# The feed-forward down products: seven instead of six row block pairs for both column chunks, four of them by seven products

### Which function is being tuned?

```python
def swiglu(x, w_gate, w_up, w_down):
    return (jax.nn.silu(x @ w_gate) * (x @ w_up)) @ w_down
...
for i in range(DEPTH_2):      
    ...
    x = layer_norm(ALPHA * x + mix.astype(x.dtype), ln_mix_g[i], ln_mix_b[i])
    x = layer_norm(ALPHA * x + swiglu(x, w_ffn_gate[i], w_ffn_up[i], w_ffn_down[i]), ln_ffn_g[i], ln_ffn_b[i])
    gate = jax.nn.sigmoid(x @ w_ple_gate[i] + b_ple_gate[i])
    x = x + (p[i] @ w_ple[i]) * gate
```

### What does the change do?

In both layers pair 6 joins the pairs that are done for both chunks together, and it is one of those done by seven products: four such pairs (2, 3, 5, 6) of seven. Each chunk then has four units left. All four of chunk 1 are done with the token tiles apart, and the transposes of the first tile stand after three units of the second tile. ScalarE's high halves ahead of the layer norm follow from the new numbers. The token sums of pair 6 are made with the others.

```diff
--- before.py
+++ after.py
@@ -61,8 +61,8 @@
 STEP = {"T": UK, "F": UK, "B": 2 * UK}
 
 
-MIXED = {"f2": 13, "fd0": 6, "fd1": 6}
-SUMS = {"f2": (2, 4, 5, 7, 9, 10, 12), "fd0": (2, 3, 5), "fd1": (2, 3, 5)}
+MIXED = {"f2": 13, "fd0": 7, "fd1": 7}
+SUMS = {"f2": (2, 4, 5, 7, 9, 10, 12), "fd0": (2, 3, 5, 6), "fd1": (2, 3, 5, 6)}
 SUM_FIRST = {"f2": 0, "fd0": len(SUMS["f2"]), "fd1": len(SUMS["f2"]) + len(SUMS["fd0"])}
 
 
@@ -1100,7 +1100,7 @@
                     fn(Hhi[:, 2 * c:2 * c + 2, :], hm, ACT.Copy).then_inc(S["h_hi"], 1)
                 high_halves(landed(f"fd{i}_0") + AHEAD)
                 down = landed(f"fd{i}_1")
-                high_halves(down - APART - 1 + SPLIT)
+                high_halves(down - KF2 // UK + MIXED[f"fd{i}"] + SPLIT)
                 logs()
                 layer_norm(2 * i + 1, 0)
                 high_halves(down - 2 + AHEAD)
@@ -2921,9 +2921,9 @@
                     product(f"fu{i}_{c}", XThi, XTlo)
 
                 mixed_pairs(f"fd{i}", Hhi, Hlo, lambda p: (S["h_lo"], n * i + p + 1))
-                product(f"fd{i}_1", Hhi, Hlo, MIXED[f"fd{i}"], KF2 // UK - APART - 1)
-                tiles_apart(f"fd{i}_1", Hhi, Hlo, True, {(1, APART): lambda: turn_tile(b_turn, 2 * i + 1, 0)},
-                            APART + 1)
+                tail = KF2 // UK - MIXED[f"fd{i}"]
+                tiles_apart(f"fd{i}_1", Hhi, Hlo, True, {(1, tail - 1): lambda: turn_tile(b_turn, 2 * i + 1, 0)},
+                            tail)
 
                 def second_tile():
                     turn_half(b_turn, 2 * i + 1, 1, 0)
```

### Where does the old version spend its time?

One profiled execution on the slowest core, in us unless ns is written; L12 is line 12 of the kernel. 1 busy time (PEld: TensorE's weight loads), 2 busy tenths in 40 slices (PEclk: granted clock), 3 DMA queues, 4 the chain that ended last, 5 costly groups with the idle time before them and its releaser, 6 DMA issues.

```text
span 1212.5 us, 18519 instructions
## 1 busy us (share of the span) xinstructions
PE 1205.2 (99%) x7370; PEld 1044.1 (86%) x7370; DVE 663.8 (55%) x1148; ACT 679.1 (56%) x913; POOL 862.3 (71%) x373
## 2 busy tenths in 40 slices
PE   9999999999999999999999999999999999999998
PEld 8987888888888888899999888888789878888877
DVE  6847546331346689556662345437653673544855
ACT  6873757655476655446544454445456666444543
POOL 7977468649978800968589788882877548998194
PEclk9999999999999999999999999999999999999999
DMA  9756355537656656746466766664658445676572
GB/s 302 214 159 174 108 154 157 156 90 223 209 156 192 192 171 210 212 131 191 122 184 216 252 192 190 191 191 156 219 157 281 132 120 169 191 201 187 161 219 70
DMA packets 147772, 218.32 MB, mean 180 GB/s; under 512 B 9392, under 2 KB 79591, under 8 KB 147687
## 3 DMA queue, kind: packets, MB, share of 16 engines
q1 hardware_dynamic: 144295, 209.92, 57.3%
q10 hardware_dynamic: 3392, 7.23, 1.7%
HBM read 216.08 MB, written 1.05 MB: 179 GB/s over the span
## 4 chain that ended last, share of the span: by engine, by line
PE 93%; POOL 4%; DVE 2%; ACT 1%; DMA 0%; issue 0%; SPq 0%; DVEq 0%; ACTq 0%
PE acc L2280 18%; PE acc L2287 9%; PE acc L2317 8%; PE acc L2319 8%; PE acc L2318 8%; PE pm L2333 5%; POOL wlo L640 4%; PE acc L2324 4%; PE acc L2326 4%; PE acc L2327 4%; PE acc L2751 2%; PE acc L2753 2%; PE acc L2752 2%; PE acc L2246 2%; PE acc L2247 2%; PE acc L2248 2%
## 5 line engine op out<-in xcount | busy, mean ns | idle before, releaser
L640 POOL TENSOR_TENSOR wlo<-raw,whi 128x1024 fp32r<-128x1024 f32 (+4 forms) x366 | 857.0, 2371 | 337.8 <-ACT whi L654 228.1
L654 ACT ACTIVATE whi<-raw 128x1024 fp32r<-128x1024 f32 (+4 forms) x404 | 403.4, 1022 | 211.7 <-PE acc L2287 53.8
L2280 PE MATMUL acc<-XT,whi 128*128 128x512 f32 x960 | 229.9, 391 | 0.2 <-DVE XT L1224 0.2
L2280 PEld LDWEIGHTS acc<-XT,whi 128*128 128x128 f32 x960 | 176.2, 188 | 35.1 <-issue 0.6
L2287 PEld LDWEIGHTS acc<-XT,wlo 128*128 128x128 f32 x960 | 123.3, 191 | 4.8
L2287 PE MATMUL acc<-XT,wlo 128*128 128x256 f32 x960 | 124.8, 283 | 0.0
L2317 PE MATMUL acc<-whi,XT 128*128 128x512 f32 (+4 forms) x296 | 112.6, 380 | 0.1
L2324 PE MATMUL acc<-XT,whi 128*128 128x256 f32 x392 | 111.9, 285 | 0.0
L2326 PE MATMUL acc<-XT,whi 128*128 128x256 f32 x392 | 110.9, 283 | 0.0
L2327 PE MATMUL acc<-XT,wlo 128*128 128x256 f32 x392 | 110.9, 283 | 0.0
L2319 PE MATMUL acc<-whi,XT 128*128 128x512 f32 (+4 forms) x296 | 110.0, 372 | 0.0
(11 more groups left out here) (537 smaller groups left out, 2279.1 us busy)
## 6 DMA issues: line engine op xcount, KB each, us to landing
raw<-in_w_in SPq DMA_DIRECT2D x68, 512.0 KB, 3.9
raw<-in_w_ff SPq DMA_DIRECT2D x64, 512.0 KB, 3.7
raw<-in_w_gate SPq DMA_DIRECT2D x44, 512.0 KB, 4.1
raw<-in_w_up SPq DMA_DIRECT2D x44, 512.0 KB, 3.9
raw<-in_w_down SPq DMA_DIRECT2D x44, 512.0 KB, 3.9
raw<-in_w_in_mix SPq DMA_DIRECT2D x36, 512.0 KB, 4.2
raw<-in_w_branch SPq DMA_DIRECT2D x16, 512.0 KB, 3.8
raw<-in_w_out_mix SPq DMA_DIRECT2D x16, 512.0 KB, 3.6
```

What stands on the lines that cost most here:

```text
L640: nc.gpsimd.tensor_tensor(piece(wlo, u), piece(raw, u), piece(whi, u).bitcast(F32), ALU.subtract).then_inc(S["w_lo"], 1)
L654: return nc.scalar.activation(out_, in_, func, **k)
L2280: T.matmul(acc[:, n % 2, f, :], piece(whi, u)[:, i, f * P:(f + 1) * P], XT[:, :, k, :], start=k == 0, stop=False)
```

### How long did it take before?

| what | value |
|---|---|
| time, median of 3 (lowest, highest) | 1214.76 us (1214.69, 1214.79) |
| the profiled execution: its time, its span | 1214.64 us, 1212.5 us |
| TensorE matmul busy | 1205.2 us, 99% of the span |
| VectorE, ScalarE, GpSimd busy | 663.8, 679.1, 862.3 us |
| chain that ended last: TensorE, GpSimd, VectorE | 93%, 4%, 2% |
| DMA | 218.32 MB, mean 180 GB/s |

### What was predicted before the run?

TensorE, running almost without a gap, was taken to set the end: -0.7 - 0.4 + 1.6 + 1.4 = +1.9 us a layer, +3.8 us for both, a little taken off: 1218.2 us, range 1215.2 to 1219.8 us.

### Did it help?

Run time stayed within half a per cent, up by 0.29%.

The changed kernel takes 1217.88 us (median of 8 runs), the kernel before 1214.72 us beside it: ratio 1.0029, 95% interval 1.002 to 1.0037. The change costs 3.2 us. The profiled execution took 1217.83 us with a span of 1216.0 us, 3.5 us more than before. The granted clock is 1.0, full speed, in both.

The account below looks back on a forecast made before the run.

Parts of the forecast that it names:

- two new waits in each layer: Down product, each layer: TensorE waits for VectorE's sum lows, 1.6 us, and at the first token tile's transposes, 1.4 us.
- Three matmuls saved, 0.7 us: Down product, each layer: TensorE does three matmuls fewer, at 0.23 us each, saving 0.7 us.
- The 0.4 us wait for GpSimd at the first tile's last unit: First token tile's last unit: the 0.43 us wait may go, as GpSimd does eight lows instead of ten, starting later.
- The wait for the sum lows, put at 1.6 us: Second of two successive seven-product pairs: VectorE's sum lows ready at 862.2 and 864.5 us, wanted at 861.5 and 863.6.
- TensorE wants them at 861.5: Second successive seven-product pair: TensorE, ending the pair before at 859.44 us, wants the first sum low at 861.5 us.
- the prediction's own early sum lows of pair 5: Former seven-product pair: its last two lows take VectorE 2.35 us, not 4.55, as GpSimd has not begun; done at 855.5 us.
- spread GpSimd's interference evenly: Second successive seven-product pair: once GpSimd begins, each of VectorE's two sum lows takes about 2.3 us.
- The wait of the transposes, put at 1.4 us: First token tile's transposes: they come three units after that tile's end instead of four, costing 1.4 us a layer.
- there is no slack. One unit less, six matmuls, is 1.4 us of waiting: Transposes: VectorE needs 5.7 us from residual to last scaled half, ending 886.30 us; transposes begin at 885.86 us.
- The other side: Fourth sum pair: VectorE keeps ahead of TensorE, no first wait, +0.3 us a layer left, 1215.3 us; no own chance given.

### Why was the prediction right, and where its terms were off?

Here a pair is two row blocks of the down product, done for both column chunks; in a pair by seven products VectorE first makes sums of weight blocks and their low halves, called sum lows. The tail is the last units of chunk 1, done with the token tiles apart: five before, four after. The prediction, 1218.2 us with two new waits in each layer outweighing the three saved matmuls, was right: 1217.88 us, 3.2 us slower than before. The main cause of the outcome is the fourth pair by seven products: with pair 6 done by eight products and all else as changed the kernel takes 1214.9 us, 3.0 us less. The pair saves 0.68 us of matmuls a layer and loses 2.15 us, because VectorE's second sum low takes 3.41 us instead of 1.22 us while GpSimd makes low halves beside it. In the kernel before the same delay cost pair 5 only 0.25 us, since VectorE was further ahead of TensorE there, by an estimate some 2 us (at 2.35 us for both, its sum lows would have been ready at 855.5 us, where TensorE wanted the last at 857.6); a second such pair right behind the first uses up 1.9 us of that lead (6.67 us of VectorE against 4.76 us of TensorE). With two low halves of weights more given to VectorE, and GpSimd beginning behind them, the pair loses 0.18 us and the kernel takes 1213.7 us. The shorter tail is the second cause: alone it costs the kernel before 1.2 us, and in the changed kernel about 0.5 us a layer, 1.1 us of waiting at the transposes less a wait for GpSimd that goes.

Point by point, per layer:

- Three matmuls saved, 0.7 us: 0.68 us by the count of matmuls.
- The 0.4 us wait for GpSimd at the first tile's last unit goes: yes, and it was worth more. From the tail to the transposes 0.77 us were lost before, and after 0.28 us, of which 0.18 us are the wait for the transposes below; so 0.67 us went.
- The wait for the sum lows, put at 1.6 us: right in its mechanism, too small in its size; pair 6 loses 2.15 us. The last sum low was ready about when forecast, at 864.28 us against 864.5. The mis-sized step is "TensorE wants them at 861.5": it was reckoned from 859.44 us, when VectorE's next work behind the pair before began, but TensorE had begun its own next matmul at 859.24 us, and the 0.25 us that pair 5 lost before, by its own late sum lows, had gone, as the prediction's own early sum lows of pair 5 imply. TensorE wanted pair 6's first sum low at about 860.95 us. Since pair 5's 0.25 us are won back, the net loss by late sum lows is 1.9 us.
- The prediction also spread GpSimd's interference evenly, 2.3 us for each low and two waits of 0.7 and 0.9 us. That does not change the sum, as the second low ends last either way, but the first low took 1.2 us and the last 3.41 us, and 0.16 us are lost at the first and nearly all the rest at the second. VectorE's first sum low began 0.16 us ahead of GpSimd and took its usual 1.2 us, while GpSimd's first two low halves took 3.30 and 3.39 us instead of 2.40; VectorE's second began behind GpSimd's first and took 3.41 us. The Trainium skill, "SBUF — State Buffer", section "Who interferes with whom", calls the port pair that VectorE shares with GpSimd an exclusive lock, and says that a VectorE instruction with two SBUF inputs contends with a GpSimd instruction that reads SBUF. The same section of the Trainium skill says that the order of issue decides who blocks. The trace agrees with both: each was held by the one that had begun before it.
- The wait of the transposes, put at 1.4 us: 1.1 us in the first layer (TensorE could have begun them at 886.34 us and began at 886.52 us; from there they took 0.96 us longer than before). The mis-sized step is "there is no slack. One unit less, six matmuls, is 1.4 us of waiting": in the first layer before, VectorE needed 5.71 us from the residual to the scaled half, with a gap of 0.29 us in its chain. In the second layer before, and in both layers after, it needed about 5.45 us, so 0.26 us of the 1.36 us did not come. In the second layer the wait came to 1.25 us.

The sum forecast was +1.9 us a layer, less a little; measured were +1.71 and +1.83 us in the profiles. It came nearer than its terms: in the first layer the sum lows cost 0.3 us more than was put in, the transposes cost 0.3 us less, and 0.3 us more of GpSimd's old wait went. So part of the nearness is luck. The other side, that VectorE keeps ahead at the fourth sum pair and 1215.3 us result, did not happen. When it was made to happen by relieving GpSimd of two lows, the kernel took 1213.7 us; the last two of these terms make up most of what lies between. Delaying GpSimd without relieving it gave 1218.73 us: TensorE then waits 1.7 us a layer for GpSimd's own low halves.

### What carries over to other kernels?

Work saved on a full engine is worth its time only if the helpers that feed it can give it sooner: here 0.68 us of saved matmuls asked for a low half, four sums and more from VectorE, which falls 1.9 us behind TensorE with every such pair. Where a hand-over of work to another engine coincides with the last operations that the bottleneck waits for, look at single durations, not at sums: one of eight operations was late, and the same delay had cost only 0.25 us where the helper was further ahead. Before taking away the wait that ended last, ask which one ends just behind it; here delaying GpSimd replaced one wait by another; of the two remedies tried, only giving it less to do helped.

### What did the runs show of the hardware that was not expected?

- VectorE and GpSimd slow each other where both read two SBUF tiles, and in whole instructions: VectorE's 128x1024 low took 3.41 us in place of 1.22, GpSimd's first two 3.30 and 3.39 us in place of 2.40. VectorE's ended 1.1 us after GpSimd's first, and GpSimd's second 2.3 us after VectorE's, each about its usual time. With GpSimd begun 2.25 us later, its ten lows took 1.94 us less. VectorE's eleven folds (additions of the products' parts to the sums in SBUF), which read one operand from PSUM, ran beside GpSimd in 7.03 to 7.04 us, and GpSimd's lows beside them kept their 2.40 us (2.39 to 2.41 in the run that began GpSimd later).
- The list of TensorE's waits by matmul left out part of the loss. Pair 5 of the kernel before, its last by seven products, lost 0.25 us with no wait listed for its matmuls; there it showed only as a wait of the weight load, which stands ahead of the matmul (us, times; kernel before, the tile of the sum lows):

```profile
L1728 DVE TENSOR_TENSOR XT<-hsum,XT x6: 1215/1221/3420, 836.4 to 854.3; 128x1024 fp32r<-128x1024 f32 x6
...
  PEld pm L2751: 0.4, 1
```

In the kernel after the weight loads' 2.4 us are likewise nearer to the 2.15 us that the pair lost than the matmul's 1.7 us.
